# A two-layer streaming encoder: normalisations merged into the programs that follow, shared-expert products reordered

## The chip, the cores and the metric

The kernel runs on one core of one Trainium2 chip. The metric is the device time of one execution, in microseconds (us). TensorE does the matmuls, ScalarE (ACT) the activations and many copies, VectorE (DVE) the elementwise work and reductions, GpSimd (POOL) builds constants and issues indirect DMAs, and SyncE (SP) issues most of the other DMAs. About 0.3% (8 us) is what a measurement of this kernel can tell from no change.

## The reference, cut to what matters

544 tokens (512 of a prompt, 32 of a sample) go through two layers. Each layer has two sub-layers, a mixer and a mixture of experts, and each sub-layer starts with an RMS normalisation, a scale and a shift that depend on the group:

```python
def rms_norm(x, g):
    y = xf * lax.rsqrt(jnp.mean(xf * xf, axis=-1, keepdims=True) + EPS)
    return (y * g).astype(x.dtype)

# per layer, for prompt and sample
hp = rms_norm(xp, norm_g[l, 0]) * (1.0 + mp[1]) + mp[0]
qa, ka, va, qb, kb, vb = ab_project(hp, ab_w_in[i], ab_qk_g[i])      # layer 0: h @ w_in, D=1024 -> 3072
xc, o_pre, gate_pre = jnp.split(h @ w_in, (C_INNER, 2 * C_INNER))     # layer 1: D -> 2 * 1024 + 8 gates
...
hp = rms_norm(xp, norm_g[l, 1]) * (1.0 + mp[4]) + mp[3]

def moe_tokens(h, rw, rb, w1, w3, w2, s1, s3, s2):
    s = jax.nn.sigmoid(h @ rw)                   # 64 experts
    _, idx = lax.top_k(s + rb, TOP_K)            # 8 of them
    g = jnp.take_along_axis(s, idx, axis=-1)
    g = g / jnp.sum(g, axis=-1, keepdims=True) * ROUTE_SCALE
    routed = moe_dispatch(h, idx, g, w1, w3, w2)
    shared = (jax.nn.silu(h @ s1) * (h @ s3)) @ s2
    return (routed + shared).astype(h.dtype)
```

Everything is float32.

## The kernel before

The kernel is written out by hand: each stage is a program (`nc.Block`) in which every engine runs its own list of instructions in the order written, with semaphores between them. Between two programs stands a barrier of all engines, SP included: nothing of the next program starts on any engine before every engine is through with the last one. The 1024 features lie as 8 slices of 128 partitions (`KT` = 8), the 544 tokens along the free dimension, in `g.xT` (the residual stream) and `g.hT` (the normalised input). A matmul over the tokens is two halves of 272 columns (`HALVES`), and one slice of a product is two such matmuls; the profile counts each of these float32 matmuls as two instructions (x32 for the 8 slices).

`adaln` is a program of its own and is called four times: for layer 0's projection, layer 0's experts, layer 1's projection, layer 1's experts. ScalarE takes the square root of the mean square (L299), VectorE its reciprocal (L325), and then VectorE scales slice after slice (L329, 16 instructions), with ScalarE adding the shift behind it (L303, 16 instructions, two a slice). SP meanwhile issues the first loads of the next stage (`prefetch`). TensorE has nothing to do in three of the four; in the one of layer 1's projection (`summed=False`) it also sums the squares (L312), since nobody did so before.

After them come:

- `ab_project` (layer 0): 16 products of 128 output rows with weights from a ring of two slabs `ring` (L409), one product of small tables `oh` and `t5` behind the first (L415, which waits for all five small loads, `small_in`), then the values, transposes and stores.
- `c_project` (layer 1): first the gate product with `wg` (L1833, 2 gates of 8 slices, 4 output rows each; it waits for the loads of `wg` and `bif` by `wg_in`), then 16 products from `ring` (L1847).
- `dispatch` (both layers): the router product with `rw` (L1064), transposes of `hT` to token rows in pairs (`turn_rows`, L1075; ScalarE copies them to `htok`, L1155, SP stores them to `h_rows`), the logits to token rows (L1093), then on VectorE the top 8 and a long chain of small steps that builds the tables `bexp`, `to_row` and `from_row`. TensorE takes part in the chain with small products: the transposes of `sel` (L1101), `diagk` (L1106), `place` (L1109), `blocks` (L1112), `cum` (L1120), `owns` (L1124), and the table products (L1131). Between them, written out by hand, stand the four shared products `shared_up` (L1083): `w1s` and `w3s`, each for two halves of 128 outputs, 8 slices each. They use PSUM tiles 1 and 0.
- `experts`: 63 loads of expert weights in 5 slots by SP, 46 blocks of tokens, then rounds for the rest.

TensorE's list in `dispatch` is a fixed order: an instruction that waits holds back all that stand behind it.

Of the kernel before, what the change touches and what calls it, by code (L numbers as in the profile page):

```python
# [278 lines left out]
def adaln(g, l, s, prefetch, summed=True):  # L279

    nc = g.nc
    sq_done, odd_done, pair_done, ss_done, std_done, h_half, vec, h_done = (g.sem(x) for x in (
        "sq_done", "odd_done", "pair_done", "ss_done", "std_done", "h_half", "vec", "h_done"))
    with ExitStack() as c:
        std, rstd = g.sb("std", [P, T], c), g.sb("rstd", [P, T], c)
        with nc.Block() as block:  # L288
            @block.sync
            def _(sp):  # L290
                prefetch(sp)

            @block.scalar
            def _(act):
                if not summed:
                    for k in range(0, KT, 2):
                        act.activation(g.hT[:, k], g.xT[:, k], ACT.Square).then_inc(sq_done, 1)
                    act.wait_ge(ss_done, 1)
                act.activation(halves(std[:]), both(g.ps[:, 0]), ACT.Sqrt, bias=g.epsv[:], scale=1.0 / D).then_inc(std_done, 1)  # L299
                for k in range(KT):  # L300
                    act.wait_ge(h_half, 2 * (k + 1))
                    for t0, n, gr in GROUPS:
                        act.activation(g.hT[:, k, t0:t0 + n], g.hT[:, k, t0:t0 + n], ACT.Identity,  # L303
                                       bias=g.modT[:, l, 3 * s, k, gr:gr + 1]).then_inc(h_done, 1)

            @block.tensor
            def _(pe):
                if not summed:
                    for k in range(0, KT, 2):
                        pe.wait_ge(pair_done, k // 2 + 1)  # L310
                        for t0, n, c0 in HALVES:
                            last = pe.matmul(g.ps[:, 0, c0:c0 + n], g.ones[:], g.hT[:, k, t0:t0 + n],  # L312
                                             start=(k == 0), stop=(k == KT - 2))
                    last.then_inc(ss_done, 1)

            @block.vector
            def _(dve):
                if not summed:
                    for k in range(0, KT, 2):
                        dve.tensor_tensor(g.hT[:, k + 1], g.xT[:, k + 1], g.xT[:, k + 1], ALU.mult).then_inc(odd_done, 1)  # L320
                        dve.wait_ge(sq_done, k // 2 + 1)
                        dve.wait_ge(odd_done, k // 2 + 1)
                        dve.tensor_tensor(g.hT[:, k], g.hT[:, k], g.hT[:, k + 1], ALU.add).then_inc(pair_done, 1)
                dve.wait_ge(std_done, 1)
                dve.reciprocal(rstd[:], std[:]).then_inc(vec, 1)  # L325
                dve.wait_ge(vec, 1)
                for k in range(KT):
                    for t0, n, gr in GROUPS:
                        dve.scalar_tensor_tensor(out=g.hT[:, k, t0:t0 + n], in0=g.xT[:, k, t0:t0 + n],  # L329
                                                 scalar=g.scaleA[:, l, s, k, gr:gr + 1], in1=rstd[:, t0:t0 + n],  # L330
                                                 op0=ALU.mult, op1=ALU.mult).then_inc(h_half, 1)
                dve.wait_ge(h_done, 2 * KT)


def ab_project(g, a):
# [5 lines left out]
    with ExitStack() as c:  # L341
# [4 lines left out]
        std, rstd = g.sb("std", [P, 2, T], c), g.sb("rstd", [P, 2, T], c)  # L346
        raw_out, q_part = g.sem("raw_out"), g.sem("q_part")
# [29 lines left out]
        with nc.Block() as block:  # L377
            @block.sync
            def _(sp):
                sp.dma_start(cktok[:, :, 0, :], I["cache_a_k"][0, 0].rearrange("(t p) h c d -> p t (h c d)", p=P)  # L380
# [18 lines left out]
            def _(pe):  # L399
                for i in range(16):  # L400
# [58 lines left out]
            def _(act):  # L459
                for i in range(17):  # L460
# [40 lines left out]
            def _(dve):  # L501
                dve.wait_ge(small_in, 80)
# [465 lines left out]
def dispatch(g, l):  # L968

    nc, I = g.nc, g.I  # L970
    with ExitStack() as c:
        rw, rb, w1, w3, w2 = g.rw, g.rb, g.w1s, g.w3s, g.w2s
        w_in, rb_in, ws_in = g.rw_in, g.rb_in, g.ws_in
# [38 lines left out]

        N_IOTAS = 14
        with nc.Block() as block:  # L1014
            @block.sync
            def _(sp):
                sp.dma_start(sched[:], I["schedule"].to_broadcast([NE, 3, NE])).then_inc(sched_in, 16)
# [41 lines left out]
            def _(pe):  # L1059
                pe.wait_ge(w_in, 16)  # L1060
                for k in range(0, KT, 2):
                    for t0, n, c0 in HALVES:
                        for odd in range(2):
                            last = pe.matmul(g.ps[odd * NE:(odd + 1) * NE, 1, c0:c0 + n], rw[:, k + odd, :],  # L1064
                                             g.hT[:, k + odd, t0:t0 + n], start=(k == 0), stop=(k == KT - 2))
# [1415 lines left out]
```

## Time and profile before

| | |
|---|---|
| median of 3 runs | 2564.4 us (2560.62 to 2568.48) |
| the profiled execution | 2568.13 us, its span 2566.0 us |
| TensorE busy | 2249.9 us (88% of the span) |
| VectorE, ScalarE, GpSimd busy | 765.3, 469.9, 216.1 us |
| mean granted TensorE clock | 0.923 of full speed |

A timeline row gives the start, the length, the engine, the line of the kernel, the operation with the names of its output and inputs and its shape, how many instructions are merged, and in brackets how long the engine was idle before and what it waited for. `SPq` is SP issuing a DMA, and its length is the time of issuing, not of the transfer. "PEq L288" as what was waited for is the barrier at the end of a normalisation program. "issue" is a wait that the profile puts down to nothing (a DMA, where the program waits for one). The row of a window gives its bounds and length, then busy time and instructions of PE, PEld, DVE, ACT and POOL, the granted clock of TensorE (1.00 is 2.4 GHz, 0.50 is 1.2 GHz), the DMA share and GB/s.

### The profile page before, as it was taken

The numbers are of one execution on the slowest core, as the hardware profiler recorded it, in microseconds if no ns is written. First come the engines' busy times: TensorE is split into PE (matmuls) and PEld (weight loads), VectorE is DVE, ScalarE is ACT, GpSimd is POOL, SyncE is SP. The second block draws the span as 40 slices with busy tenths as digits, with TensorE's granted clock in tenths as the row PEclk, the third lists the DMA queues.
The fourth block names the chain that finished last, engine by engine and source line by source line (L and its number), as shares of the span: only waits on it lengthen the run. The fifth ranks groups of instructions, "written<-read, shape, count | busy, mean of one in ns | idle before, by whom it ended". The sixth has DMA issues, their size and how long they took to land. (4 is left out here: it accounts for less than half of the span.)

```text
span 2566.0 us, 39496 instructions
## 1 busy us (share of the span) xinstructions
PE 2249.9 (88%) x16101; PEld 1197.6 (47%) x16101; DVE 765.3 (30%) x1724; ACT 469.9 (18%) x1026; POOL 216.1 (8%) x265
## 2 busy tenths in 40 slices
PE   5999599987899999999845989889699999999963
PEld 3784255586533333333233776559543333333333
DVE  2452367324211111111165122451511111111118
ACT  2210144312211111111102212100411111111100
POOL 0000000000111111111100000000111111111100
PEclk8999698788999999999967999979899999999986
DMA  7210576312799999999672240030679999999946
GB/s 259 75 65 34 182 263 214 133 66 91 294 409 399 393 412 399 375 414 400 229 278 67 66 47 20 1 99 1 239 301 393 412 402 420 370 398 394 392 173 235
DMA packets 163296, 629.63 MB, mean 245 GB/s; under 512 B 44928, under 2 KB 54944, under 8 KB 113452
## 3 DMA queue, kind: packets, MB, share of 16 engines
q1 hardware_dynamic: 133484, 548.81, 55.7%
q0 software_dynamic: 28384, 76.08, 7.7%
q8 instruction: 127, 2.08, 0.3%
q10 hardware_dynamic: 1248, 2.23, 0.2%
q14 instruction: 53, 0.43, 0.0%
HBM read 593.40 MB, written 62.87 MB: 256 GB/s over the span
## 5 line engine op out<-in xcount | busy, mean ns | idle before, releaser
L1440 PE MATMUL ps<-w,hgT 128*32 128x512 f32 x6016 | 677.7, 603 | 38.3 <-issue 32.0
L1440 PEld LDWEIGHTS ps<-w,hgT 128*32 128x32 f32 x6016 | 193.4, 111 | 451.5 <-issue 436.4
L1456 PE MATMUL ps<-w,hidT 128*32 128x512 f32 x3008 | 342.2, 595 | 2.9 <-DVE y L1570 1.8
L1563 DVE SCALAR_TENSOR_TENSOR hidq<-ps,gate,silu 128x256 f32<-128x256 f32 x94 | 45.4, 483 | 590.9 <-ACT silu L1529 582.3
L1529 ACT ACTIVATE silu<-ps 128x256 f32<-128x256 f32 x92 | 35.3, 384 | 827.8 <-PE ps L1440 827.8
L1456 PEld LDWEIGHTS ps<-w,hidT 128*32 128x32 f32 x3008 | 88.5, 109 | 187.0 <-issue 185.6
L1310 POOL DMA_INDIRECT hg<-h_rows,from_row x92 | 93.4, 1015 | 949.6 <-DVE gate L1558 895.3
L1570 DVE COPY y<-ps 128x512 f32<-128x512 f32 x92 | 63.6, 691 | 338.4 <-PE ps L1456 338.4
L409 PE MATMUL ps<-hT,ring 128*128 128x272 f32 x512 | 122.0, 397 | 18.6 <-PEq L288 18.6
L1847 PE MATMUL ps<-hT,ring 128*128 128x272 f32 x512 | 122.3, 402 | 0.0
L1432 PEld LDWEIGHTS ps<-ident,hg 128*128 128x128 f32 x768 | 82.2, 141 | 82.3 <-issue 82.3
L409 PEld LDWEIGHTS ps<-hT,ring 128*128 128x128 f32 x512 | 98.4, 193 | 39.6 <-issue 19.1
L1516 ACT ACTIVATE hgT<-ps 128x512 f32<-128x512 f32 x184 | 99.8, 594 | 73.2 <-PE ps L1432 73.2
L1847 PEld LDWEIGHTS ps<-hT,ring 128*128 128x128 f32 x512 | 99.0, 194 | 22.7 <-issue 1.9
L1432 PE MATMUL ps<-ident,hg 128*128 128x128 f32 x768 | 104.8, 279 | 2.7 <-PEq L1014 2.7
L1390 POOL DMA_INDIRECT y_pairs<-y,to_row x92 | 91.7, 996 | 74.1 <-DVE y L1570 47.9
L636 PE MATMUL ps<-kT,qT 64*32 64x32 f32 (+4 forms) x160 | 54.8, 510 | 24.7 <-DVE hT L762 16.0
L518 DVE RECIPROCAL rstd<-std 128x544 f32<-128x544 f32 x16 | 56.8, 3553 | 62.9 <-ACT std L473 55.2
L1647 PE MATMUL ps<-hid,w2s 128*128 128x272 f32 x128 | 45.9, 530 | 28.6 <-PEq L1355 24.7
L1523 ACT ACTIVATE y<-ps 128x512 f32<-128x512 f32 x92 | 54.9, 597 | 84.1 <-PE ps L1456 84.1
L432 PE MATMUL ps<-ring,hT 128*128 128x512 f32 (+1 forms) x160 | 69.3, 593 | 0.0
L1448 PEld LDWEIGHTS ps<-ident,hidq 128*128 128x128 f32 x188 | 29.5, 206 | 80.0 <-issue 75.4
(360 smaller groups left out, 2349.7 us busy)
## 6 DMA issues: line engine op xcount, KB each, us to landing
w<-in_exp_w_dram SPq DMA_DIRECT2D x384, 1024.0 KB, 14.6
modw<-in_w_mod_dram SPq DMA_DIRECT2D x40, 1024.0 KB, 5.2
yt<-y_pairs SPq DMA_DIRECT2D x8, 4096.0 KB, 15.6
ring<-in_ab_w_in_dram SPq DMA_DIRECT2D x6, 2048.0 KB, 8.8
slab<-in_w_mod_dram SPq DMA_DIRECT2D x4, 2048.0 KB, 21.5
ring<-in_c_w_in_dram SPq DMA_DIRECT2D x4, 2048.0 KB, 11.0
w<-in_ab_w_out_dram SPq DMA_DIRECT2D x1, 4096.0 KB, 12.9
h_rows<-htok SPq DMA_DIRECT2D x8, 512.0 KB, 2.6
```

Of the source, the lines that this page charges most:

```text
L409: last = pe.matmul(g.ps[:, i % 2, c0:c0 + m], ring[:, n % 2, k, j * P:(j + 1) * P], g.hT[:, k, t0:t0 + m], start=(k == 0), stop=(k == KT - 1))
L432: last = pe.matmul(g.ps[0:m, i % 2, 0:512], g.hT[:, k, t0:t0 + m], ring[:, n % 2, k, :], start=(k == 0), stop=(k == KT - 1))
L518: step(dve.reciprocal(rstd[:, i % 2], std[:, i % 2]))
L1310: pool.indirect_dma_start(g.hg[q % 2][:], None, g.h_rows[:], bass.IndirectOffsetOnAxis(g.from_row[:, q:q + 1], 0), bounds_check=T - 1, oob ...
L1390: pool.indirect_dma_start(pairs, bass.IndirectOffsetOnAxis(g.to_row[:, q:q + 1], 0), y[q % 2][:], None, bounds_check=8 * PAIR_ROWS - 1, oo ...
L1432: last = pe.transpose(flat(TURN[k // 4])[:, (k % 4) * P:(k % 4 + 1) * P], hg[b][:, k * P:(k + 1) * P], g.ident[:])
L1440: last = pe.matmul(flat(UP)[UNIT * j:UNIT * j + UNIT, :].rearrange("p (a n) -> p a n", a=2), hgT[:, k, UNIT * j:UNIT * j + UNIT], w13[slot ...
L1456: last = pe.matmul(flat(Y[half])[UNIT * j:UNIT * j + UNIT, :], hidT[:, k, UNIT * j:UNIT * j + UNIT], w2[slots[j]][:, k, half * 512:half * ...
L1516: act.activation(hgT[:, half * 4:half * 4 + 4, :], flat(TURN[half]).rearrange("p (k t) -> p k t", k=4), ACT.Copy).then_inc(done, 1)
L1523: act.activation(y[q % 2][:, 0:512], flat(Y[0]), ACT.Copy).then_inc(y_act, 1)
L1570: dve.tensor_copy(y[q % 2][:, 512:1024], flat(Y[1])).then_inc(y_dve, 1)
L1847: last = pe.matmul(g.ps[:, i % 2, c0:c0 + m], ring[:, n % 2, k, j * P:(j + 1) * P], g.hT[:, k, t0:t0 + m], start=(k == 0), stop=(k == KT - 1))
```

## The change

`adaln` is gone. Its instructions are now four helpers, and a small class `Norm` holds the semaphores. ScalarE's, VectorE's and (in layer 1's projection) TensorE's part stands at the head of the lists of `ab_project`, `c_project` and `dispatch`, and SP's first loads at the head of SP's. There are four barriers fewer. TensorE waits for the slices of `hT` one by one (in `dispatch` two by two), so it may start with the first. In `dispatch` the shared products get a new order and new PSUM tiles (`w1s` of the first half in tile 2), the transposes for token rows use banks 6 and 7, and the loads `w1s`, `w3s`, `w2s` get a semaphore each.

```diff
+def norm_act(g, act, nm):
+    act.activation(halves(nm.std), both(g.ps[:, 0]), ACT.Sqrt, bias=g.epsv[:], scale=1.0 / D).then_inc(nm.std_done, 1)
+    for k in range(KT):
+        act.wait_ge(nm.h_half, 2 * (k + 1))
+        for t0, n, gr in GROUPS:
+            act.activation(g.hT[:, k, t0:t0 + n], g.hT[:, k, t0:t0 + n], ACT.Identity,
+                           bias=g.modT[:, nm.l, 3 * nm.s, k, gr:gr + 1]).then_inc(nm.h_done, 1)
...
@@ ab_project
             def _(sp):
+                a.first_loads(sp)
...
                     for k in range(KT):
+                        if i == 0:
+                            pe.wait_ge(nm.h_done, 2 * k + 2)
                         for t0, m, c0 in HALVES:
...
             def _(act):
+                norm_act(g, act, nm)
...
             def _(dve):
+                norm_dve(g, dve, nm)
@@ c_project
             def _(pe):
+                norm_squares_pe(g, pe, nm)
                 pe.wait_ge(wg_in, 32)
                 for gate in range(2):
                     for k in range(KT):
+                        if gate == 0:
+                            pe.wait_ge(nm.h_done, 2 * k + 2)
@@ dispatch, TensorE
+                for k in range(0, KT, 2):
+                    pe.wait_ge(nm.h_done, 2 * k + 4)
...
+                    if k < KT - 2:
+                        pe.wait_ge(g.w1_in, 16)
+                        shared_up(0, w1, 2, up1, [k // 2])
+                last.then_inc(lg, 1)
...
-                for i in range(2, 8):
+                for i in range(2, 10):
                     turn_rows(i)
+                shared_up(0, w1, 2, up1, [3, 4, 5, 6, 7])
                 pe.wait_ge(sg, 2)
-                pe.wait_ge(ws_in, 48)
                 pe.wait_ge(sel_done, 2)
...
                 last.then_inc(mt_done, 1)
-                shared_up(0, w1, 1, up1, [0, 1])
+                pe.wait_ge(g.w3_in, 16)
+                shared_up(0, w3, 0, up3, [0, 1])
                 pe.wait_ge(key_done, 1)
...
-                for i in range(8, 10):
-                    turn_rows(i)
-                shared_up(0, w1, 1, up1, [4, 5])
+                shared_up(0, w3, 0, up3, [4, 5])
...
-                shared_up(0, w3, 0, up3, range(KT))
-                pe.wait_ge(ht_out, 10)
+                shared_up(1, w1, 1, up1, range(KT))
                 for tt, (t0, n) in enumerate(TILES):
...
-                pe.wait_ge(sil_done, 1)
-                shared_up(1, w1, 1, up1, range(KT))
                 pe.wait_ge(hid_done, 1)
                 shared_up(1, w3, 0, up3, range(KT))
+                pe.wait_ge(g.w2_in, 16)
```

TensorE at the start of `ab_project`, before (the names in brackets are what an instruction waits for: `ring_in0` the first weight slab, `small_in` the five small loads):

```order
L143 UNCONDITIONAL_BRANCH
L306 UNCONDITIONAL_BRANCH [waits barrier_Pool_Activation_PE_DVE_SP_release]
L398 UNCONDITIONAL_BRANCH [waits barrier_Pool_Activation_PE_DVE_SP_release]
L409 MATMUL ps<-hT,ring 128x272 [waits ring_in0_42]
L409 MATMUL ps<-hT,ring 128x272 x15
L415 MATMUL ps<-oh,t_47 4x512 [waits small_in_48]
```

and of the change (`h_done` counts the halves of the slices that ScalarE has shifted):

```order
L403 UNCONDITIONAL_BRANCH [waits barrier_Pool_Activation_PE_DVE_SP_release]
L416 MATMUL ps<-hT,ring 128x272 [waits h_done_62,ring_in0_42]
L416 MATMUL ps<-hT,ring 128x272
L416 MATMUL ps<-hT,ring 128x272 [waits h_done_62]
L416 MATMUL ps<-hT,ring 128x272
...
L422 MATMUL ps<-oh,t_47 4x512 [waits small_in_48]
```

One barrier is gone, and each slice of the first product has a wait of its own.

TensorE in `dispatch` from the router product (`rw`) to `diagk`, before (`ident,hT` are the transposes to token rows, `ident,sel` those of the selection):

```order
L1064 MATMUL ps<-hT,rw 64x272 x16
L1075 MATMUL ps<-ident,hT 128x128 x8
L1093 MATMUL ps<-fold_196,lgT 128x64 x4
L1093 MATMUL ps<-fold_196,lgT 32x64
L1075 MATMUL ps<-ident,hT 128x128 x24
L1101 MATMUL ps<-ident,sel 64x128 x4
L1101 MATMUL ps<-ident,sel 64x32
L1083 MATMUL ps<-hT,w1s 128x272 x4
L1106 MATMUL ps<-diagk,ones 64x64
```

and of the change, from the last but one router group on:

```order
L1097 MATMUL ps<-hT,rw 64x272 x4
L1087 MATMUL ps<-hT,w1s 128x272 x2
L1097 MATMUL ps<-hT,rw 64x272 x4
L1079 MATMUL ps<-ident,hT 128x128 x8
L1108 MATMUL ps<-fold_196,lgT 128x64 x4
L1108 MATMUL ps<-fold_196,lgT 32x64
L1079 MATMUL ps<-ident,hT 128x128 x24
L1079 MATMUL ps<-ident,hT 32x128 x8
L1087 MATMUL ps<-hT,w1s 128x272 x10
L1116 MATMUL ps<-ident,sel 64x128 x4
L1116 MATMUL ps<-ident,sel 64x32
L1087 MATMUL ps<-hT,w3s 128x272 x4
```

The router product is cut in four groups, with one slice of `w1s` behind each of the first three; the other five slices, and the last pair of transposes, now stand ahead of the selection's transposes.

TensorE at the end of `dispatch`, before:

```order
L1083 MATMUL ps<-hT,w1s 128x272 x4
L1124 MATMUL ps<-owns,eidx 1x36
L1083 MATMUL ps<-hT,w3s 128x272 x16
L1131 MATMUL ps<-colhot,poshot 128x83 x40
L1083 MATMUL ps<-hT,w1s 128x272 x16
L1083 MATMUL ps<-hT,w3s 128x272 x16
```

and of the change:

```order
L1087 MATMUL ps<-hT,w3s 128x272 x4
L1139 MATMUL ps<-owns,eidx 1x36
L1087 MATMUL ps<-hT,w1s 128x272 x16
L1145 MATMUL ps<-colhot,poshot 128x83 x40
L1087 MATMUL ps<-hT,w3s 128x272 x16
```

Behind `owns` stand two blocks of 8 slices where three stood.

## Rows read from the trace of the kernel before

**Rows 1.** The page: granted clock in 40 slices of the span.

```profile
PEclk8999698788999999999967999979899999999986
```

**Rows 2.** Waits of TensorE, whole run: waiting line, releaser, total us, times, longest.

```profile
PE ps L1440 <- issue: 32.0, 11, 5.5
PE ps L1064 <- PEq L288: 27.6, 2, 13.8
...
PE ps L409 <- PEq L288: 18.6, 1, 18.6
...
PE ps L1833 <- PEq L288: 12.6, 1, 12.6
```

**Rows 3.** Timeline around layer 0's first normalisation and the first product.

```profile
40.34 1.37 SPq L2419 DMA_DIRECT2D ring<-in_ab_w_in_dram  x2
...
46.93 6.71 ACT L303 ACTIVATE hT<-hT,modT 128x512 f32<-128x512 f32 x16 [4.57 <-DVE hT L329]
...
57.15 0.42 SPq L2428 DMA_DIRECT2D t<-in_t_bias_dram  x1
...
58.01 9.45 PE L409 MATMUL ps<-hT,ring 128*128 128x272 f32 x32 [18.61 <-PEq L288]
...
67.38 1.02 PE L415 MATMUL ps<-oh,t 32*4 32x512 f32 x2
```

**Rows 4.** DMA issues by tile: how many, KB each, us from issue to landing.

```profile
ring<-in_ab_w_in_dram SPq DMA_DIRECT2D x1, 2048.0 KB, 8.8
...
cw<-in_c_conv_w_dram SPq DMA_DIRECT2D x1, 4.0 KB, 5.2
...
w1s<-in_sh_w_dram SPq DMA_DIRECT2D x1, 1024.0 KB, 7.5
...
sched<-in_schedule_dram SPq DMA_DIRECT2D x1, 48.0 KB, 2.6
```

**Rows 5.** Timeline around layer 1's first normalisation and the gate product.

```profile
1371.37 5.08 SPq L2375 DMA_DIRECT2D cw<-in_c_conv_w_dram  x4
...
1373.25 6.71 ACT L303 ACTIVATE hT<-hT,modT 128x512 f32<-128x512 f32 x16 [4.57 <-DVE hT L329]
...
1380.48 17.62 PE L1833 MATMUL ps<-hT,wg 128*4 128x272 f32 x64 [12.55 <-PEq L288]
```

**Rows 6.** Timeline of layer 0's second normalisation and dispatch: ScalarE, TensorE, GpSimd.

```profile
611.05 6.71 ACT L303 ACTIVATE hT<-hT,modT 128x512 f32<-128x512 f32 x16 [4.57 <-DVE hT L329]
...
630.63 1.09 ACT L1155 ACTIVATE htok<-ps 128x512 f32<-128x512 f32 x2 [1.35 <-DMA h_rows<-htok]
...
618.27 5.51 PE L1064 MATMUL ps<-hT,rw 128*64 128x272 f32 x32 [13.83 <-PEq L288]
...
630.82 0.74 PE L1101 MATMUL ps<-ident,sel 128*64 128x128 f32 x5 [0.82 <-DVE sel L1187]
...
645.70 0.28 PE L1124 MATMUL ps<-owns,eidx 64*1 64x36 f32 x2 [3.37 <-DVE owns L1257]
...
665.38 9.29 PE L1083 MATMUL ps<-hT,w1s 128*128 128x272 f32 x32
674.51 7.50 PE L1083 MATMUL ps<-hT,w3s 128*128 128x272 f32 x32
...
621.80 2.08 POOL L1046 MEMSET hg<- 128x1088 f32 x2
...
667.70 1.10 POOL L1310 DMA_INDIRECT hg<-h_rows,from_row  x1 [16.45 <-DVE from_row L1281]
```

**Rows 7.** The same of layer 1's dispatch, TensorE.

```profile
1811.62 6.16 PE L1064 MATMUL ps<-hT,rw 128*64 128x272 f32 x32 [13.75 <-PEq L288]
...
1824.82 0.74 PE L1101 MATMUL ps<-ident,sel 128*64 128x128 f32 x5 [0.81 <-DVE sel L1187]
```

**Rows 8.** Windows: attention, and layer 0's router product.

```profile
293.00:512.00 219.00, 198.40 (x2012) 116.54 (x2012) 125.91 (x359) 82.25 (x244) 0.73 (x1) 0.81 0.61 214
...
618.27:623.78 5.51, 5.51 (x33) 3.31 (x34) 0.00 (x0) 1.45 (x2) 4.10 (x14) 0.70 0.04 13
```

More of the change, by code:

```diff
@@ L276, in scale_rows @@
         in1=g.normg[:, l, s, :].unsqueeze(2).to_broadcast([P, KT, 2]), op0=ALU.add, op1=ALU.mult)
[L279 to L332, printed above, removed]
@@ new lines, in norm_squares_dve, with norm_squares_pe @@
+def norm_squares_dve(g, dve, nm):
+    for k in range(0, KT, 2):
+        dve.tensor_tensor(g.hT[:, k + 1], g.xT[:, k + 1], g.xT[:, k + 1], ALU.mult).then_inc(nm.odd_done, 1)
+        dve.wait_ge(nm.sq_done, k // 2 + 1)
+        dve.wait_ge(nm.odd_done, k // 2 + 1)
+        dve.tensor_tensor(g.hT[:, k], g.hT[:, k], g.hT[:, k + 1], ALU.add).then_inc(nm.pair_done, 1)
+def norm_squares_pe(g, pe, nm):
+    for k in range(0, KT, 2):
+        pe.wait_ge(nm.pair_done, k // 2 + 1)
+        for t0, n, c0 in HALVES:
+            last = pe.matmul(g.ps[:, 0, c0:c0 + n], g.ones[:], g.hT[:, k, t0:t0 + n],
+                             start=(k == 0), stop=(k == KT - 2))
+    last.then_inc(nm.ss_done, 1)
@@ new lines, in norm_act, with norm_dve @@
+def norm_act(g, act, nm):
[5 more added lines that the diff above has]
+                           bias=g.modT[:, nm.l, 3 * nm.s, k, gr:gr + 1]).then_inc(nm.h_done, 1)
+def norm_dve(g, dve, nm):
+    dve.wait_ge(nm.std_done, 1)
+    dve.reciprocal(nm.rstd, nm.std).then_inc(nm.rstd_done, 1)
+    dve.wait_ge(nm.rstd_done, 1)
+    for k in range(KT):
+        for t0, n, gr in GROUPS:
+            dve.scalar_tensor_tensor(out=g.hT[:, k, t0:t0 + n], in0=g.xT[:, k, t0:t0 + n],
+                                     scalar=g.scaleA[:, nm.l, nm.s, k, gr:gr + 1], in1=nm.rstd[:, t0:t0 + n],
+                                     op0=ALU.mult, op1=ALU.mult).then_inc(nm.h_half, 1)
@@ L1011, in flat @@
             return g.ps[:, b // 2, (b % 2) * 512:(b % 2) * 512 + 512]
+        small = flat(6)
         N_IOTAS = 14
@@ L1059, in _ @@
             def _(pe):
[L1060 to L1065, printed above, removed]
-                last.then_inc(lg, 1)
                 def turn_rows(i):
@@ L1074, in turn_rows @@
                     for j in range(4):
-                        last = pe.transpose(flat(5 + i % 2)[0:n, j * P:(j + 1) * P],
+                        last = pe.transpose(flat(6 + i % 2)[0:n, j * P:(j + 1) * P],
                                             g.hT[:, half_row * 4 + j, t0:t0 + n], g.ident[:])
@@ L1086, in shared_up @@
                         last.then_inc(done, 1)
+                pe.wait_ge(w_in, 16)
+                for k in range(0, KT, 2):
+                    pe.wait_ge(nm.h_done, 2 * k + 4)
+                    for t0, n, c0 in HALVES:
+                        for odd in range(2):
+                            last = pe.matmul(g.ps[odd * NE:(odd + 1) * NE, 1, c0:c0 + n], rw[:, k + odd, :],
+                                             g.hT[:, k + odd, t0:t0 + n], start=(k == 0), stop=(k == KT - 2))
+                    if k < KT - 2:
+                        pe.wait_ge(g.w1_in, 16)
+                        shared_up(0, w1, 2, up1, [k // 2])
+                last.then_inc(lg, 1)
                 for i in range(2):
@@ L1193, in _ @@
                 dve.wait_ge(mt_done, 1)
-                step(dve.tensor_tensor_scan(cum[:], g.ps[0:NE, 0, 0:T], zr[:], 0.0, ALU.add, ALU.add))
+                step(dve.tensor_tensor_scan(cum[:], g.ps[0:NE, 1, 0:T], zr[:], 0.0, ALU.add, ALU.add))
                 count = cum[:, T - 1:T]
@@ L1200, in _ @@
                 dve.wait_ge(kr_done, 1)
-                step(dve.tensor_scalar(above[:], flat(4)[0:NE, 0:NE], key[:, 0:1], None, ALU.is_gt))
+                step(dve.tensor_scalar(above[:], small[0:NE, 0:NE], key[:, 0:1], None, ALU.is_gt))
                 step(dve.tensor_reduce(rank[:], above[:], AX, ALU.add))
@@ L1211, in _ @@
                 dve.wait_ge(be_done, 1)
-                dve.tensor_copy(g.bexp[:, 0:NE], flat(4)[0:1, NE:2 * NE]).then_inc(tables, 1)
+                dve.tensor_copy(g.bexp[:, 0:NE], small[0:1, NE:2 * NE]).then_inc(tables, 1)
                 dve.wait_ge(tables, 1)
@@ L1217, in _ @@
                 dve.wait_ge(st_done, 1)
[L1218 removed]
+                step(dve.tensor_copy(firsts[:], small[0:NE, 2 * NE:2 * NE + 2]))
                 step(dve.scalar_tensor_tensor(out=delta[:], in0=firsts[:, 0:1], scalar=float(P), in1=offs[:], op0=ALU.mult, op1=ALU.subtract))
```

65 lines of the change are left out of this document (43 added, 22 removed).

## The prediction

> **What bounds the kernel now.** I read the granted clock first: it is near full speed but for the stretches where TensorE rests or works thinly [rows 1]. Then TensorE's waits, since it is busy 88% of the span: ranked by length, among those with a single cause, stand three lines released by the barrier that ends a normalisation program, 27.6 us in two (the experts' stages), 18.6 us and 12.6 us [rows 2]. They are 58.8 us in four waits; before each, nothing of TensorE stands in the way. The experts' own waits, 32.0 us, are for weights whose loads start with that program, so they move with it and neither grow nor shrink [rows 2]. So every us by which a stage hands over sooner should reach the end, unless another wait takes its place. Each of the four is costed on its own, in the times of the profiled execution; everything that follows a stage is taken to shift with it.
>
> **Prices used in all four.** Eight slices of a 128-row product cost 7.50 us at full clock, 0.94 a slice; the same block after thin work took 9.29 us [rows 6]. ScalarE finishes a slice every 6.71/8 = 0.84 us [rows 6]. That is less than 0.94, so TensorE, once started on the first slice, never waits for the next. After a rest the clock starts at 1.2 GHz: layer 0's router product had a mean clock of 0.70 over 5.51 us, so 3.3 us at half [rows 8]; the first product took 9.45 instead of 7.50, so 3.9 us; the gate product 17.62 instead of 15.0, so 5.2 us; layer 1's router product, 0.65 us longer than layer 0's, 4.6 us [rows 3, 5, 7]. Mean 4.25 us, which costs 2.1 us. This is paid before and after the change, since TensorE rests ahead of each stage either way; only its scatter (1.65 to 2.6 us) is open.
>
> **Layer 0's projection.** The barrier came at 58.0, though ScalarE was through at 46.93 + 6.71 = 53.64: SP was last, issuing small loads until 57.57 [rows 3]. After: the first slice is ready at 47.8, the first weight slab at 40.34 + 8.8 = 49.1 [rows 3, 4]. So the slab sets the start, 49.2, and the product ends at 58.65. Behind it stands the table product, which needs the small loads, the last of them issued at 57.15, late by SP's own queue, that doesn't change. A small load landed 2.6 us after its issue [rows 4]: 59.8. It started at 67.38 [rows 3]; gain **7.6 us**, of the 8.8 that the start gives. Bounds: 8.8 if the load is there in time, 5.0 if it takes the 5.2 us of a strided one [rows 4].
>
> **Layer 1's projection.** The first slice is ready at 1373.25 + 0.84 = 1374.1. The gate product also waits for `wg` and `bif`, which are issued ahead of the first `cw`; that one was issued at 1371.37 and landed 5.2 us later, at 1376.6 [rows 4, 5]. No row gives the landing of the two; I take 1376.2, near `cw` because they share its way behind 4 MB of weight slabs. Start 1380.48 before: gain **4.3 us**, bounds 3.9 (with `cw`) and 6.4 (first slice).
>
> **Layer 0's dispatch, its start.** Two slices are ready at 611.05 + 2 x 0.84 = 612.7 [rows 6]; `w1s`, issued third in a program that starts 13 us ahead of the router product, at 605.3, landed 7.5 us after its issue, at 614.1 [rows 4], while the first router group runs. To the logits there are now the router product (3.8 us at full clock, 5.51 less half of 3.3) and three shared slices (2.8), plus 2.1 for the clock: 8.7, so 621.5 instead of 618.27 + 5.51 = 623.8 [rows 6]. Gain 2.3, with three slices done on the way.
>
> **The selection is now late.** On TensorE's list the last transposes and five shared slices come ahead of the selection's transposes (L1101), and those release the whole chain on VectorE, the expert tables and the first expert loads. Before, TensorE waited there 0.82 us for VectorE [rows 6]. Now the last transpose needs ScalarE's copies, done at 631.7 before and 2.3 sooner now, 629.4; it ends at 630.0, and five slices (4.7, and 0.2 to fill) end at 634.9: **4.1 us later** than 630.82, though the selection, for which TensorE waited until 630.8, is ready at 628.5. From there on the chain keeps its distances, also the wait of 3.37 us for `owns` [rows 6]: TensorE reaches it early with either order. Behind it one block of eight slices is missing. The last block follows the table products as `w1s` did, at 9.29 us, so what is missing is the one of 7.50 [rows 6]. End: 7.5 - 4.1 = **3.4 us** sooner. In layer 1 the old router product began 5.5 us after two slices were ready, as in layer 0, and took 6.16 [rows 7]: 0.65 us more for the logits, **4.0 us**, with the selection 3.5 us late. Bounds of each: 1.5 and 5.5, from the scatter of the clock, from the last block at 7.50, and from copies that may come later.
>
> What this lateness touches and I cost at nothing: the first gathers, issued at 667.70 [rows 6], move to 671.8, while the expert program starts at 680; 8 us is room for a transfer. The first expert loads are late by 1 to 4 us too, behind the same chain, and have 35 us.
>
> GpSimd's constants now run beside the normalisation, from 605.3; before they ended at 623.9 after some 5.7 us [rows 6]. That is until 611.0, so the overlap with VectorE's scaling, from 610.1, is under 1 us. Beside that: the Trainium skill (Advanced Engine Details and Errata, GPSIMD Details) has GpSimd share SBUF interfaces with VectorE when that reads two inputs, as the scaling does. No row has the two side by side; by this rule up to 0.9 us would be lost in each dispatch and the time be 2547.
>
> **The sum.** 7.6 + 4.3 + 3.4 + 4.0 = 19.3 us off the profiled 2568.1: 2548.8. That execution lies 3.7 us above the median of 2564.4, so against the median the forecast is **2545 us** (-0.75%). The bounds add up to 11.9 and 26.2 us: 2538 to 2552.5.
>
> **Rivals.**
>
> *The loads, not the normalisation, set the handover, and the late selection eats both dispatches* (chance 0.12). For it: three of the four starts rest on a load that never had to be early, and two of these loads have no row of their own. Gains 5.0 + 3.9 + 1.5 + 1.5 = 11.9: 2552. Against it: the slab and `cw` have rows.
>
> *The groups are too thin to wake the clock* (0.05). A slice takes TensorE 0.94 us and ScalarE 0.84 at full clock, so with every handshake the work could be broken up, and all of it in the normalisation run at 1.2 GHz. First product 15 us: gain 3.3. Gate product 15.0 for the first gate: 22.5 us in all against 17.6, gain -0.6. Dispatch: 6.6 us become 13.2, the logits come at 625.9, 2.1 later, and the gain turns into -1.0 and -0.4. Sum 1.3: 2563, no change. Against it: at half clock a slice takes 1.9 us, so the list has no gaps at all just when it would matter, and such a dense stretch woke after 3.3 us [rows 8]. The Trainium skill has this as a rule of its own (TensorE: Matmul & The Clock Gate, HAM oscillation): gaps between groups of matmuls throw the clock back each time. By that rule the time would be 2563; these rows speak against it here.
>
> *Slower: attention falls into low clock* (0.03). It has 219 us at a mean clock of 0.81, so about 83 us at half, some 50 of them while TensorE is at work [rows 8]. Everything before it now comes 7.6 us sooner, and the spells may fall otherwise. Each further us at half costs 0.5 us. All of the stretch at half would cost some 65 us: 2610. It decides from 54 us more of it, 27 us lost; the three runs of before, 8 us apart, show that the spells do vary, but by a third of that.
>
> *The lists don't do what they say*, a wait that holds everything (the load of `w2s`, the last slice): 0.03, no change, 2564. The order shows none ahead of the first slices.
>
> **How the numbers follow.** Forecast 0.77, its own range 2538 to 2552.5; rivals 0.12, 0.05, 0.03, 0.03. Runs differ by 8 us, so I widen both sides by some 3: 2535 to 2556. It holds the forecast and the first rival. This kernel's measurements can tell 0.3% (8 us) from no change: faster takes the forecast and the first rival, 0.89 with a little off for its upper end, 0.88; same 0.09; slower 0.03.
>
> **What would show it.** The first product (now L416) starts near 49 instead of 58, and a wait of about 1 us stands ahead of the table product; if none, the step on the small loads is wrong. The gate product (L1853) starts 2.0 to 3.0 us after its first slice, waiting for a load. In the dispatches the router groups have no idle time between them; `sel` waits for TensorE some 6 us and no longer the other way round; `owns` still costs 3.4 us; one block less stands behind it. The waits of the expert stages stay as they are. The prediction is wrong if the clock in attention moves by over 0.05, if a gather is waited for at the experts' start, or if the small loads come later than 62.

## The result, and the profile after

| | kernel before | changed kernel |
|---|---|---|
| median | 2562.9 us (2554.2 to 2569.7, 7 runs) | 2545.1 us (2534.9 to 2549.7, 7 runs) |
| ratio, 95% interval | | 0.9922 (0.990 to 0.9944) |
| the profiled execution | 2568.1 us | 2534.9 us |
| TensorE busy | 2249.9 us | 2237.6 us |

The forecast of 2545 us holds. The two profiled executions are 33 us apart, though, and the medians 18: the trace of the changed kernel is the fastest of its seven runs. So a reader who compares the two traces has to find some 16 us that the change did not make.

**Waits of TensorE in the changed kernel**, whole run (waiting line, releaser, total us, times, longest), against [rows 2]:

```profile
PE ps L1097 <- ACT hT L322: 16.9, 2, 8.5
PE ps L416 <- DMA ring<-in_ab_w_in_dram: 10.0, 1, 10.0
PE ps L1853 <- DMA bif<-in_c_b_if_dram: 7.3, 1, 7.3
PE ps L1139 <- DVE owns L1272: 6.7, 2, 3.4
PE ps L1079 <- ACT htok L1169: 6.6, 5, 3.1
```

The barrier waits of the three lines, 58.8 us, are gone; 34.2 us stand in their places, now released by a slice, a weight slab and a small load. The wait for `owns` is as long as before (6.7 us in both dispatches). The one ahead of `turn_rows` (L1079), for ScalarE's copies, has grown from 1.6 to 6.6 us.

**The projections.** Timeline of the changed kernel (start us, duration, engine, line, operation, idle time before and what ended it), layer 0, then layer 1:

```profile
40.61 1.37 SPq L2443 DMA_DIRECT2D ring<-in_ab_w_in_dram  x2
49.63 10.41 PE L416 MATMUL ps<-hT,ring 128*128 128x272 f32 x32 [9.97 <-DMA ring<-in_ab_w_in_dram]
60.09 1.02 PE L422 MATMUL ps<-oh,t 32*4 32x512 f32 x2
...
1335.71 0.73 DVE L300 TENSOR_TENSOR hT<-xT 128x544 f32<-128x544 f32 x1 [1.69 <-PEq L78]
1348.96 6.71 ACT L322 ACTIVATE hT<-hT,modT 128x512 f32<-128x512 f32 x16 [4.57 <-DVE hT L333]
1350.98 17.21 PE L1853 MATMUL ps<-hT,wg 128*4 128x272 f32 x64 [7.34 <-DMA bif<-in_c_b_if_dram]
1368.12 2.10 PE L1867 MATMUL ps<-hT,ring 128*128 128x272 f32 x8
```

From the ring's issue to the table product it is 19.5 us, before 27.0 [rows 3]: 7.5 gained. In layer 1 the ring product starts 32.4 us after the first square (DVE L300), before 37.3: 4.9 gained.

**Layer 0's dispatch**, TensorE of the changed kernel and the one ScalarE and one VectorE row it hangs on:

```profile
592.83 2.08 PE L1097 MATMUL ps<-hT,rw 128*64 128x272 f32 x8 [8.51 <-ACT hT L322]
594.84 2.18 PE L1087 MATMUL ps<-hT,w1s 128*128 128x272 f32 x4
...
600.73 1.18 PE L1087 MATMUL ps<-hT,w1s 128*128 128x272 f32 x4
601.85 1.14 PE L1097 MATMUL ps<-hT,rw 128*64 128x272 f32 x8
602.92 1.09 PE L1079 MATMUL ps<-ident,hT 128*128 128x128 f32 x8
...
611.66 1.09 ACT L1169 ACTIVATE htok<-ps 128x512 f32<-128x512 f32 x2 [3.15 <-DMA h_rows<-htok]
612.31 1.89 PE L1079 MATMUL ps<-ident,hT 128*32 128x128 f32 x8 [3.09 <-ACT htok L1169]
613.99 5.32 PE L1087 MATMUL ps<-hT,w1s 128*128 128x272 f32 x20
619.15 0.75 PE L1116 MATMUL ps<-ident,sel 128*64 128x128 f32 x5
620.03 1.28 DVE L1209 TENSOR_TENSOR_SCAN cum<-ps,zr 64x544 f32<-64x544 f32 x1 [9.44 <-PE ps L1116]
...
633.95 0.22 PE L1139 MATMUL ps<-owns,eidx 64*1 64x36 f32 x2 [3.37 <-DVE owns L1272]
634.10 7.60 PE L1087 MATMUL ps<-hT,w1s 128*128 128x272 f32 x32
641.54 3.70 PE L1145 MATMUL ps<-colhot,poshot 128*128 128x83 f32 x32
...
652.12 9.29 PE L1087 MATMUL ps<-hT,w3s 128*128 128x272 f32 x32
662.78 1.06 PE L1447 MATMUL ps<-ident,hg 128*128 128x128 f32 x8 [1.37 <-PEq L1025]
```

Router groups and shared slices follow each other without a gap, as written. Then TensorE stands 3.09 us, because ScalarE can't overwrite `htok` before the store of its old rows is through. The transposes of `sel` come at 619.15 and VectorE has waited 9.44 us for them.

To compare stages between traces I take distances, not clock times. A dispatch is measured from the start of the last products before the normalisation (before 603.25 and 1796.68, changed 583.13 and 1766.48) to the experts' first transposes. All us:

| trace | turns start | `sel` | `owns` | table products | experts |
|---|---|---|---|---|---|
| before, layer 0 | 20.5 | 27.6 | 42.5 | 51.6 | **80.1** |
| changed, layer 0 | 19.8 | 36.0 | 50.8 | 58.4 | **79.7** |
| before, layer 1 | 21.0 | 28.1 | 43.0 | 52.3 | **80.9** |
| changed, layer 1 | 18.6 | 33.7 | 48.5 | 56.1 | **77.4** |

So the stages gained 7.5 + 4.9 + 0.5 + 3.5 = 16.4 us, against a forecast of 19.3. The dispatch of layer 0, with 0.5 instead of 3.4, is the one that failed. And attention, which the change doesn't touch, took 13 us less in this trace than in [rows 8], and the stretch from layer 0's experts to the first square of layer 1 took 4.4 us less (677.4 before, 672.9 here), with the same instructions. Together they make up the 16 us. Attention:

```profile
core 0: us, PE busy (x) PEld busy (x) DVE busy (x) ACT busy (x) POOL busy (x), PEclk, DMA share, GB/s
285.00:491.00 206.00, 185.06 (x2011) 110.73 (x2011) 125.25 (x355) 82.31 (x244) 0.73 (x1) 0.86 0.65 230
```

### The profile page after: what moved, and what is told of

Same layout as the page of the kernel before. It is cut to its first block and busy times, and to the rows that moved or that the text cites. A ratio compares the mean times of both kernels' runs of the same rounds, so it can differ in the third digit from the quotient of the medians.

```text
span 2533.2 us, 39454 instructions
## 1 busy us (share of the span) xinstructions
PE 2237.6 (88%) x16101; PEld 1190.0 (47%) x16101; DVE 765.4 (30%) x1724; ACT 469.9 (19%) x1026; POOL 215.7 (9%) x265
## 3 DMA queue, kind: packets, MB, share of 16 engines
q8 instruction: 127, 2.08, 0.3%
## 5 line engine op out<-in xcount | busy, mean ns | idle before, releaser
L1455 PE MATMUL ps<-w,hgT 128*32 128x512 f32 x6016 | 674.1, 600 | 37.4 <-issue 31.2
L416 PEld LDWEIGHTS ps<-hT,ring 128*128 128x128 f32 x512 | 99.0, 194 | 31.3 <-DMA ring<-in_ab_w_in_dram 10.1
L1463 PEld LDWEIGHTS ps<-ident,hidq 128*128 128x128 f32 x188 | 29.5, 206 | 80.1 <-issue 75.5
## 6 DMA issues: line engine op xcount, KB each, us to landing
slab<-in_w_mod_dram SPq DMA_DIRECT2D x4, 2048.0 KB, 21.5
ring<-in_c_w_in_dram SPq DMA_DIRECT2D x4, 2048.0 KB, 11.9
```

Source lines behind the costliest of these rows:

```text
L1455: last = pe.matmul(flat(UP)[UNIT * j:UNIT * j + UNIT, :].rearrange("p (a n) -> p a n", a=2), hgT[:, k, UNIT * j:UNIT * j + UNIT], w13[slot ...
```

## The experiments

My theory: the projections gain what their first slices allow; the dispatch gains by the joining and loses by the late selection; attention's clock is chance. Rivals: the moved products are what pays in the dispatch; the change, by starting attention earlier, sets its clock.

**One part at a time.** `proj_only` has the joined projections and the old dispatch; `disp_only` the reverse; `l1_proj` only layer 1's projection.

> The normalisation joined to the two projection programs, the dispatch with its own normalisation program as before. Theory (the profile's stage sums): the layer-0 projection gives 7.3 us and the layer-1 projection 4.9 us, together 12.2, so about 2550.7 us beside 2562.9, ratio 0.9952; its dispatches take 80 to 81 us from the last product of the stage ahead to the first transpose of the experts, as in [rows 6]. Rival A (the 12.8 us that lie between the two profiled executions in the attention, which the change does not touch, belong to the change): a gain of 20 us or more here or in the kernel with the dispatch change alone, and attention at a granted clock near 0.86 in the kernel that has it, 0.81 in the other. Under the theory the attention's clock differs from one execution to the next (0.81 to 0.86) with no relation to which part is in.

> The dispatch changed alone, the projections with their own normalisation programs as before. Theory: layer 0 gives 0.5 us and layer 1 gives 3.5 us, together 4.0 us, about 2559 us, ratio 0.9984, hardly to be told from no change; from the last product of the stage ahead to the first transpose of the experts 79.7 us in layer 0 and 77.4 us in layer 1. Rival B (the 0.5 us of layer 0 was chance of one execution, and the forecast's 3.4 us is what it gives): 7.4 us, ratio 0.997, with 76.7 us in layer 0.

> The kernel before with the layer-1 projection changed alone. Theory: from the first square to the first ring product 32.4 us instead of 37.3, the whole 4.9 us faster, ratio 0.998; the attention of layer 0 runs as it may, 523 to 536 us from the table product to the stage ahead of the dispatch. Rival (the start of the layer-0 projection sets the attention's clock: the four traces with the projection changed show 522.9 to 531.0 us there, the two with it unchanged 535.9 and 536.3): near 536 us again.

Measured: `proj_only` 0.9949 (0.993 to 0.9969), `disp_only` 0.9984 (0.9961 to 1.0008), `l1_proj` 0.9991 (0.9967 to 1.0015). By the medians that is 16 and 11 us for the first two, by the ratios 13 and 4, which agrees with the stages' 12.2 and 4.0; no part alone gives the 20 us of rival A. The 4.9 us of the third (0.998) lie inside its interval, as does no change. The stages themselves repeat well: dispatches in `disp_only` 79.6 and 78.5 us (79.7 and 77.4 expected), in `proj_only` 80.1 and 80.8; the projection of `l1_proj` 32.3 us from square to ring product (before 37.3). The 0.5 us of layer 0 was no chance, against rival B.

Attention in `l1_proj`, whose code up to there is the kernel before's, against [rows 8]:

```profile
291.00:525.00 234.00, 213.09 (x2012) 124.13 (x2012) 126.06 (x359) 82.79 (x244) 0.73 (x1) 0.75 0.56 201
```

234 us at a clock of 0.75, against 219 at 0.81 and 206 at 0.86, for the same products (2011 or 2012 of them in the traces). Over all 14 traces the stretch from the table product to the dispatch took 522.9 to 550.1 us: with the old layer-0 projection 535.9, 536.3 and 550.1; with the new one 522.9, 523.0, 523.1, 530.8, 531.0, 533.1, 534.0, 536.8, 536.8, 537.0 and 547.2. The rival that the start sets the clock falls as a rule, since the same new start gives both 523 and 547; that it shifts the odds a little these counts can't exclude.

**The two delays ahead of the selection.** `htok3` gives the rows three buffers:

```diff
-        htok = g.sb("htok", [P, 2, D], c)
+        htok = g.sb("htok", [P, 3, D], c)
...
-                    if tt >= 2:
-                        act.wait_ge(h_stored[tt % 2], 16 * (tt // 2))
+                    if tt >= 3:
+                        act.wait_ge(h_stored[tt % 3], 16)
```

`sel_first` puts the selection's transposes ahead of slices 3 to 7, and spreads these over the chain:

```diff
-                shared_up(0, w1, 2, up1, [3, 4, 5, 6, 7])
                 pe.wait_ge(sg, 2)
                 pe.wait_ge(sel_done, 2)
...
-                shared_up(0, w3, 0, up3, [0, 1])
+                shared_up(0, w1, 2, up1, [3, 4])
```

with [5], [6], then [7] and `w3s` [0] in the next gaps, [1] to [5] ahead of `owns`, [6] and [7] behind it. `sel_htok3` has both.

> The changed kernel with three buffers for the turned rows instead of two, so that the seventh copy no longer waits for the first store. Theory (the wait for the store, 3.15 us in layer 0 and 2.47 + 1.00 us in layer 1, stands on the path, since TensorE idles 3.09 and 2.41 us ahead of the turn of the last rows and the selection's transposes are behind it): the selection's transposes come 3 us sooner in layer 0 and 2.4 us sooner in layer 1, the same is gained at the experts, and the clock after the turns does not fall to 0.50; 5.5 us in all, ratio to the changed kernel 0.998, about 2539.5 us. Rival (the wait is refilled later: VectorE's selection is late next and the transposes wait for it instead): under 2 us.

> The changed kernel with the selection's transposes right behind the turned rows, ahead of the slices 3 to 7 of the shared products, and these slices spread over the gaps of the table work (two, one, one, two and five slices, two left behind the owner product). Theory (late selection eats the gain): the transposes start 5.3 us sooner in both layers, the wait for the owners (3.37 us) goes to nearly nothing since 11 slices instead of 8 lie behind the transposes, 3.4 to 4.0 us a layer at the experts, 7 to 8 us in all, about 2537 us. Rival (the owners were never the bound, the number of products in front of the experts is): no more than 1 us, with the 3.37 us coming back as a wait ahead of the table products.

> Both edits together on the changed kernel: three buffers for the turned rows and the selection's transposes ahead of the slices 3 to 7. Each alone took 3.0 to 3.1 us from layer 0's dispatch (79.65 to 76.56 and 76.67 us) and 0.6 to 0.7 us from layer 1's (77.38 to 76.82 and 76.66). Theory (late selection and the store's wait are two delays in series, and the clock takes back one block's 1.8 us or not): 73.5 to 75.5 us in layer 0 and 74 to 76 us in layer 1; the transposes start 27.6 to 28.5 us after the last product of the stage ahead, as early as before. Rival (the selection of VectorE is what holds them next, or the clock takes everything back in the three long blocks): 76 to 77 us in both. The whole kernel 2535 to 2541 us, ratio to the kernel before about 0.9905.

| | `sel`, layer 0 | `owns` | experts | experts, layer 1 |
|---|---|---|---|---|
| changed (two traces) | 35.9, 36.0 | 50.7, 50.8 | 79.6, 79.7 | 78.8, 77.4 |
| `htok3` | 31.4 | 46.2 | 76.6 | 76.8 |
| `sel_first` | 30.7 | 46.0 | 76.7 | 76.7 |
| `sel_htok3` | 27.0 | 41.7 | 72.4 | 73.6 |

In layer 0 each is worth 3.0 to 3.1 us and both 7.2, so they stand in series, and the sum is even a little more than the parts. In layer 1 each alone gave 0.6 to 2.2, both 3.8 to 5.2. Over both layers each alone gave 3.6 to 5.1 us, less than the 5.5 and the 7 to 8 expected: in layer 1 the transposes did come 2.2 and 4.2 us sooner than in the changed kernel's first trace, but the blocks behind them took longer (the last one of `sel_first` 10.43 us instead of 9.29). Both together did better than expected, 72.4 and 73.6 us. `sel_first` also nearly removed the wait for `owns`. Its row:

```profile
629.32 0.22 PE L1139 MATMUL ps<-owns,eidx 64*1 64x36 f32 x2 [0.61 <-DVE owns L1273]
```

3.37 us became 0.61, since eleven slices instead of eight lie between `sel` and `owns`. But what `htok3` gains by `owns` (4.6 us in layer 0) is partly given back: its next block of eight slices took 10.56 us and the last one 7.60, where the changed kernel's took 7.60 and 9.29. Nor is its wait for a store gone: ScalarE waits 2.17 us for one ahead of the 32 last rows. TensorE's waits for `htok` are 2.5 us in all there, instead of 6.6.

The whole times don't resolve this: 0.9919, 0.9918 and 0.9903, each with an interval of about 0.003 either side, against 0.9922.

**Are the slices between the router's groups free?** `no_slices` takes them out of the gaps and puts all eight behind the turned rows:

```diff
-                    if k < KT - 2:
-                        pe.wait_ge(g.w1_in, 16)
-                        shared_up(0, w1, 2, up1, [k // 2])
```

> The changed kernel with the router's four groups running by themselves, and all eight slices of the first shared product in one stretch behind the turned rows. Theory (the gaps between the normalised slices are worth filling): the logits are ready 2 to 3 us sooner than in the changed kernel, three slices (3.2 us) come later, the dispatch loses 0.5 to 1.5 us a layer, 80 to 81 us in layer 0. Rival (alternating the two products costs what it fills, in switching and in a lower clock): the dispatch takes the same time or up to 1 us less, 78.5 to 79.6 us in layer 0.

The rival wins by more than it asked for: 76.7 us in layer 0 (79.6) and 75.6 in layer 1 (77.4 and 78.8). The whole time, 0.991 (0.9881 to 0.9939), doesn't resolve this either. Three rows of it, the router product and the last two pairs of copies with 128 rows:

```profile
606.11 6.44 PE L1097 MATMUL ps<-hT,rw 128*64 128x272 f32 x32 [8.51 <-ACT hT L322]
...
616.98 1.09 ACT L1167 ACTIVATE htok<-ps 128x512 f32<-128x512 f32 x2 [0.63 <-DMA h_rows<-htok]
619.07 1.09 ACT L1167 ACTIVATE htok<-ps 128x512 f32<-128x512 f32 x2 [1.01 <-DMA h_rows<-htok]
```

The router alone takes 6.4 us; with three slices in between it takes 10.1. So the three cost 3.7 us, for work that is 2.8 us at full clock (in layer 1 3.1 us: 5.9 and 9.0). The granted clock says why, over the router part of the changed kernel in both layers, and of `no_slices`:

```profile
592.83:602.92 10.09, 10.09 (x45) 5.08 (x45) 3.83 (x10) 6.29 (x14) 0.00 (x0) 0.74 0.46 189
1776.08:1785.11 9.03, 9.03 (x44) 4.66 (x45) 3.83 (x10) 6.29 (x14) 0.00 (x0) 0.83 0.48 198
...
606.11:612.48 6.37, 6.37 (x33) 3.63 (x33) 3.84 (x10) 6.29 (x14) 0.00 (x0) 0.59 0.74 307
```

A mean of 0.59 over 6.37 us is 5.2 us at 1.2 GHz (41% of the clock missing, each us at half missing 0.5), and a mean of 0.74 over 10.09 us is 5.2 us as well. At half clock a router group takes longer (2.08 us) than ScalarE needs for its two slices (1.7), so there is no gap; a shared slice there costs 2.18 us and only makes the logits later.

The second thing, 2.1 us in layer 0, is the store: ScalarE waited 1.01 us for it here and 2.9 to 3.2 us in the five traces that have the slices in the gaps and two buffers. The profile shows what goes with that. In the changed kernel one packet of instructions (queue q8) is moved while the stores are under way, 5.5% of the 16 DMA engines' time in 2 us, which is 1.8 us of one engine; and where the stores should be through, at 610.7, one packet every 0.15 us still trickles. DMA in windows 606:608 (instruction queue) and 610:612 (busy share in 40 slices):

```profile
q8 instruction: 1, 0.02, 5.5%
...
DMA  6989949969694002001002001001000100100100
```

In all 14 traces that packet comes 4.5 to 6.5 us after the first turn where the slices stand in the gaps of layer 0's router, and not before 8 us, when the last copies of 128 rows are under way, where they don't (in one of these none within 8.5 us). In layer 1 it comes at 2.5 to 3 us with the slices, with waits of 2.5 to 3.0 us where there are two buffers; at 8 us in the four kernels with the old order, with waits of 1.0; and at 6 us in `no_slices`, where the long wait, 2.37 us, stands ahead of the last rows. So the moved slices also moved an instruction load among the stores. No run moves that load alone: it is the likely cause, and not a proven one.

**Joining without moving.** `join_only` is the changed kernel, but TensorE's list in the dispatch is the kernel before's, with only this added to it (and a wait for each shared weight):

```diff
                 for k in range(0, KT, 2):
+                    pe.wait_ge(nm.h_done, 2 * k + 4)
```

> The changed kernel's joined programs in all four stages, but in the dispatch TensorE keeps the kernel before's order: four router groups each waiting for its slices, no shared products between them, the eight slices of the first shared product and of its partner where they stood. Theory (joining gains, the moved products lose): the logits are ready 15.5 to 16.1 us behind the last product of the stage ahead (20.5 and 21.0 in the kernel before, 19.8 and 18.6 in the changed one), everything behind them follows at the old distances, and the dispatch takes 75.7 us in layer 0 and 75.3 us in layer 1, 3.9 and 2.1 us less than in the changed kernel. Rival (the block that the moves save pays for them): 79 us or more in both.

Measured 0.9906 (0.9879 to 0.9934), dispatches 74.1 and 74.8 us. Beside it the changed kernel, run once more, had 0.9947 (0.9923 to 0.9971); medians 2535.9 and 2547.7. These intervals overlap by little, but with the 0.9922 of the changed kernel's first measurement `join_only` overlaps widely, so the case rests on the stages. They are far apart: 79.6 and 78.8 us in the second trace of the changed kernel, so the new order of TensorE's list costs 5.4 and 4.0 us (5.5 and 2.6 by the first trace). Timeline of `join_only`, TensorE (L1076 is the router there, L1087 the turned rows, L1115 `sel`):

```profile
604.00 6.36 PE L1076 MATMUL ps<-hT,rw 128*64 128x272 f32 x32 [8.51 <-ACT hT L322]
610.29 1.09 PE L1087 MATMUL ps<-ident,hT 128*128 128x128 f32 x8
...
615.45 1.15 PE L1087 MATMUL ps<-ident,hT 128*128 128x128 f32 x8 [0.58 <-ACT htok L1170]
617.40 0.74 PE L1115 MATMUL ps<-ident,sel 128*64 128x128 f32 x5 [0.81 <-DVE sel L1203]
```

The turns start 16.0 us after the last product, `sel` 23.1, with 0.81 us for VectorE, just as in [rows 6]. Everything behind the logits kept its order and came sooner, as the theory has it; the dispatches are even 1.6 and 0.5 us shorter than expected.

> The changed kernel once more, beside the others on one chip. Theory (its profiled execution was a fast one, and what it has over the sum of the stages belongs to the attention of that execution): stages as in its first trace within 1.5 us (dispatches 78 to 80.5 and 77 to 79 us, projections 10.4 or 9.0 us for the first product), the stretch from the table product to the stage ahead of the dispatch anywhere from 523 to 550 us, the median 2543 to 2549 us. Rival: that stretch at 523 us again.

The stages came within the bounds (projection 19.5 us from issue to table product, 32.4 from square to ring product), attention's stretch took 533.1 us: the theory again.

**The load of the gate's bias.** `wg_first` issues `wg` and `bif` ahead of the two ring slabs.

> The changed kernel with the two gate loads issued ahead of the two ring slabs in the layer-1 projection. Theory (the gate product's start is set by the load of its bias, which lands 1.2 us behind the first normalised slice): it starts 1.2 us sooner behind the first square (14.1 instead of 15.3 us), then waits for ScalarE's first slice, and the ring product follows 1.2 us sooner (31.2 instead of 32.4 us). Rival (the later slices or the clock set its end): the start moves and the ring product stays within 0.4 us of 32.4.

```profile
1380.28 6.71 ACT L322 ACTIVATE hT<-hT,modT 128x512 f32<-128x512 f32 x16 [4.57 <-DVE hT L333]
1381.36 17.22 PE L1853 MATMUL ps<-hT,wg 128*4 128x272 f32 x64 [6.40 <-ACT hT L322]
```

The gate product now waits for ScalarE's slice and no longer for `bif`: 1.08 us after ScalarE's first shift instead of 2.02 (1.08 again in both kernels of the next part), 13.6 us after the first square instead of 15.3, and the ring product 30.7 instead of 32.4. The theory, with 1.7 us where 1.2 was expected (0.7 of it because the squares' sums came sooner in this trace). It takes 17.2 us from either start. Only one execution of `wg_first` was timed, 2569.6 us, so its whole time says nothing.

**Put together.** `best_gaps` is `sel_htok3` with `wg_first`. `best_nogaps` also leaves the router unbroken and has all slices behind `sel`: two, one, one, two, then five (`w1s` [6, 7], `w3s` [0, 1, 2]), `owns`, and the last five.

> The changed kernel with three buffers, the selection's transposes first and the gate loads first, the slices still between the router's groups. By the stage times of the traces so far: 7.3 us from the layer-0 projection, 6.6 from the layer-1 projection (30.7 us instead of 37.3), 7.7 and 7.2 from the dispatches (72.4 and 73.6 us), 28.8 us, ratio to the kernel before 0.9888. Rival (the clock takes back in the stretches between what the stages gain): the stages as given, and the whole at 0.991 or above.

> The same with the router's groups unbroken and all sixteen slices of the first pair of shared products behind the selection's transposes. Theory (alternation costs 3.7 us of logits for 3.2 us of work): the dispatch 0.3 to 1 us shorter than with the slices in the gaps, 71.4 to 72.1 us in layer 0; ratio 0.9885. Rival (the three slices in the gaps were free, and VectorE's table chain sets the owners): the owners' wait returns or the dispatch takes 73 to 75 us.

| trace, layer 0 | stage | TensorE busy | without work | clock |
|---|---|---|---|---|
| before | 80.1 | 58.6 | 21.5 | 0.87 |
| changed | 79.7 | 60.6 | 19.1 | 0.89 |
| `join_only` | 74.1 | 58.0 | 16.2 | 0.91 |
| `best_nogaps` | 70.5 | 56.6 | 13.9 | 0.93 |

`best_gaps`: 0.9896 (0.986 to 0.9932), median 2528.8 us, dispatches 72.3 and 73.5 us. `best_nogaps`: 0.9865 (0.9835 to 0.9895), median 2527.3 us against 2547.7 of the changed kernel measured beside it, 70.5 and 70.8 us. It beats the kernel before and the changed one; its stages give 9.1 + 8.0 + 1.6 - 0.6 = 18.1 us over the changed kernel (the last two are the projections of layers 1 and 0), the medians 20.4. From `best_gaps` its whole time can't be told. The forecast of 0.3 to 1 us for the unbroken router was too small: it gave 1.8 and 2.7. In layer 0 the logits come 3.7 us sooner and three more slices (2.8 us) stand behind `owns`, which leaves 0.9, as forecast. The rest is the clock: the last block ran at full speed where that of `best_gaps` took 9.29 us, and 0.8 of these 1.7 us were lost again at the barrier to the experts (2.15 us of waiting there instead of 1.37). In layer 1 1.0 us is the logits' and 1.6 are the clock's. The block of layer 0:

```profile
658.20 7.60 PE L1088 MATMUL ps<-hT,w3s 128*128 128x272 f32 x32
```

## Why the prediction was right, and where it was not

- **Layer 0's projection, 7.6: measured 7.5.** The slab set the start, as forecast. Two errors cancelled: the product took 10.41 us instead of 9.45 (some 5.8 us at half clock, not 3.9), and so the wait of about 1 us ahead of the table product was not seen. Where the product took 8.98 us (`proj_only`), the wait was there, 0.88 us for `t`. The step on the small loads stands; the gain was 7.0 to 8.2 us over the traces, with waits for `t` of up to 1.99 us.
- **Layer 1's projection, 4.3: measured 4.9.** The load did set the start, 1.2 us after the first slice where I had 2.1; that is the 0.9 us more, less 0.3 elsewhere. `wg_first` shows it by taking the load away.
- **Layer 0's dispatch, 3.4: measured 0.5.** Three terms were mis-sized.
  - *The logits 2.3 sooner: 0.7.* The router part took 10.1 us, not 8.7: steps of 1.06 and 1.12 us where I had 0.95 and 0.94 (1.0 us over seven steps), and 5.2 us at half clock instead of 4.25 (0.5 us).
  - *The selection 4.1 late: 8.5.* Beside those 1.6 us, the copies "that may come later", which the prediction left to its bounds, were the large one: the wait for the store grew from 1.35 to 3.15 us, TensorE stood 3.09 us for it, the turn behind that ran at half clock (1.89 instead of 1.10) and the five slices took 5.3. `htok3` moved the transposes 4.6 us forward. VectorE waited 9.44 us for them, where the signs named some 6.
  - *The missing block 7.50: 9.0.* Before, the three blocks took 9.06 + 9.29 + 7.50 = 25.9 us, now 7.60 + 9.29 = 16.9. The clock gave this 1.5 us.
  - 3.4 - 1.6 - 2.8 + 1.5 = 0.5.
- **Layer 1's dispatch, 4.0: 3.5** in one trace, 2.0 in the other. Its `sel` was 5.6 us late instead of 3.5, its blocks gave 9.2 instead of 7.5 in the first trace.
- **What I costed at nothing** held: the experts' first transposes follow the stage as before, with 1.4 us, and their waits are 31.2 us (32.0). GpSimd's last constants lay beside VectorE's scaling for 0.9 us, and its 16 instructions took 6.69 us as before: the 0.9 us a dispatch that the prediction held possible didn't come, though what ran beside them was a memset, which reads nothing.
- **The rivals.** The first (loads, and the late selection eats both dispatches; gain 11.9) was half true: the late selection ate one dispatch. The groups did not stay at half clock (1.14 us a group from 599.67 on). Attention's clock did move by 0.05 in the first trace, but to the good, and by 0.06 to the bad in a kernel with the old start. That bound of mine was one execution wide; the stretch scatters by 27 us. And the "some 50" us of work at half clock were too few: TensorE was idle for only 20.6 of the 219 us, so at least 62 of the 83 were work.
- **The step the forecast lacked:** I priced the change as it stood and never its halves. The joining alone is worth 6.0 us in each dispatch, and the new order of TensorE's list took 5.4 and 4.0 of it back in the second trace, 5.5 and 2.6 in the first.

The total came out inside the range because the two projections and layer 1 were right in mechanism and nearly in size. That it came out at 2545 to the us is luck: the forecast took 19.3 us off a median of 2564.4, the change took 17.8 off one of 2562.9, and the two differences of 1.5 us cancel.

## What to carry to other kernels

Before products are moved into gaps, look at the clock in these gaps: while TensorE runs at half speed, a gap that the full-speed durations promise may not exist, and what is put there delays the first result, by up to twice its full-speed time (2.18 us for a slice of 0.94). Put independent work behind the instruction that releases the longest chain, and enough of it to cover that chain (here eleven slices over 14 us of VectorE), not ahead of it. And compare two traces stage by stage, by distances from a common instruction: the ends of two executions differed by twice what the change did.

## What was unexpected of the hardware

- The same code of attention, some 2010 products, took 206, 216, 219 and 234 us at mean granted clocks of 0.86, 0.82, 0.81 and 0.75 in four traces (the 216 are from the changed kernel's second trace).
- Every block of 32 instructions of a shared product took one of a few times: 7.5 to 7.6, 9.0 to 9.3 or 10.1 to 10.6 us, by which low-clock spell it met. Moving the list by a few us changed which block paid.
- A store of 512 KB rows to `h_rows` held ScalarE's copy 1.0 to 1.6 us without shared slices in the router part and 2.9 to 3.15 us with them, in layer 0 of every trace with two buffers. A 16 KB load of instructions that falls among the stores goes with the longer wait in all of them; that it is the cause is likely and not proven.
- The time from the start of the span to the first ring load was 38.3 to 40.9 us over the 14 traces, for the same code.
